# A two-layer encoder step: elementwise work gathered on VectorE, and a 64-row tile spread over two halves of the array

## What was changed

VectorE takes all 31 taps of the conv; POOL's and ScalarE's taps go. `gate(3)` follows tap 22 of group 2, the rotations every eighth tap of group 3. Both layer norms' gains, biases, scale and shift go to VectorE in fused operations (subtract the mean and multiply by the gain; multiply by 1/std and add the bias; add 1 to the scale and multiply by x); POOL's L637 goes. POOL keeps padding copies and the issue of its transfers; its zero fill of result rows is issued after the first gate. The 64-row tile is projected with two weight halves in two column halves of the array (q, k and v: 256 columns each; mix output: 512 each), and ScalarE and VectorE read it out in two pieces. The first modulation's weights come in two loads each, and its first half starts when the first have landed. x is transposed over three pairs of banks, the first two tiles before the columns are ready. In the tail there are three buffers for the mixed rows, and lambda and columns are prepared after all five tiles. SP loads w_ada 2 and 3 of the next layer after the first two tiles' gathers, swaps the first two w_in loads of layer 0, and stores the result tile by tile.

```diff
+XT_BANK = [0, 2, 4, 0, 2]
...
-                        load_ada(0, n)
+                        sp.dma_start(by_k(ADA_SLOTS[0][n])[:, 0:4, :],
+                                     a["w_ada"][0].rearrange("(k p) c -> p k c", p=P)[:, 0:4, n * 512:(n + 1) * 512]).then_inc(ada_first, LANDED)
+                    for n in range(4):
+                        load(ADA_SLOTS[0][n], by_k(ADA_SLOTS[0][n])[:, 4:KD, :],
+                             a["w_ada"][0].rearrange("(k p) c -> p k c", p=P)[:, 4:KD, n * 512:(n + 1) * 512])
...
                     block_passed("s", STREAMED - 2)
+                    for t in range(2):
+                        picks_landed(sp, l, t)
                     load_ada(l + 1, 2)
                     load_ada(l + 1, 3)
-                    for t in range(4):
+                    for t in range(2, 4):
                         picks_landed(sp, l, t)
                     sp.wait_ge(ada_mm, 3 * (l + 1) + 1)
-            sp.dma_start(a["y_prompt"][0].rearrange("(t p) d -> p t d", p=P), x[:, 0:4, :]).then_inc(final_out, LANDED)
-            sp.dma_start(a["y_sample"][0], x[0:DEC, 4, :]).then_inc(final_out, LANDED)
-            sp.wait_ge(final_out, 2 * LANDED)
+            for t in range(TILES):
+                sp.wait_ge(x_done, TILES * (DEPTH - 1) + t + 1)
+                dst = a["y_sample"][0] if t == 4 else a["y_prompt"][0, t * P:(t + 1) * P, :]
+                sp.dma_start(dst, x[0:ROWS[t], t, :]).then_inc(final_out, LANDED)
+            sp.wait_ge(final_out, TILES * LANDED)
...
-                for n in range(4 * l * POOL_TAPS, 4 * (l + 1) * POOL_TAPS):
...
-                        ins = pool.tensor_tensor(pool_sum, pool_sum, scaled[n % 2], ALU.add)
...
+                    pool.wait_ge(glu_done, 1)
+                    pool.dma_start(y_dram[MIN_TILES * TILE:MAX_TILES * TILE, :].rearrange("(n p) d -> p n d", p=P),
+                                   zeros.unsqueeze(1).to_broadcast([P, (MAX_TILES - MIN_TILES) * TILE // P, D])).then_inc(y_zeroed, LANDED)
...
-                pool.wait_ge(bcf_in, 4 * LANDED * (l + 1))
-                seq(pool.tensor_scalar(scale_bc[:, :, :], scale_bc[:, :, :], 1.0, 0.0, ALU.add, ALU.add))
-
...
-                    seq(pool.tensor_tensor(x[0:r, t, :], norm_row[0:r, b, :], ln_g_bc[0:r, :], ALU.mult))
-                    seq(pool.tensor_tensor(x[0:r, t, :], x[0:r, t, :], ln_b_bc[0:r, :], ALU.add))
...
-                    seq(pool.tensor_tensor(h_row[0:r, b, :], x[0:r, t, :], scale_bc[0:r, s, :], ALU.mult))
-                    pool.tensor_tensor(h_row[0:r, b, :], h_row[0:r, b, :], shift_bc[0:r, s, :], ALU.add).then_inc(h_ready, 1)
                     pool.wait_ge(h_ready, TILES * l + t + 1)
                     pool.dma_start(h_dram[t * P:t * P + r, :], h_row[0:r, b, :]).then_inc(h_out[b], LANDED)
...
-                    r, b = ROWS[t], t % 2
-                    seq(pool.tensor_tensor(x[0:r, t, :], mixed[0:r, b, :], ln2_g_bc[0:r, :], ALU.mult))
-                    pool.tensor_tensor(x[0:r, t, :], x[0:r, t, :], ln2_b_bc[0:r, :], ALU.add).then_inc(x_done, 1)
...
-                        n = (4 * l + j) * POOL_TAPS + w
...
-                        A(scaled[n % 2], glu[:, j, c:c + CW], ACT.Copy,
-                          scale=cols[:, 64 + TAPS * j + c:65 + TAPS * j + c]).then_inc(tap_scaled, 1)
...
+                    if l or j:
+                        dve.wait_ge(conv_done, 4 * l + j)
                     V.tensor_scalar(odd_sum, glu[:, j, 1:1 + CW], tap[:, 1:2], None, ALU.mult).then_inc(conv_step, 1)
+                    for w in range(2, TAPS):
+                        dve.wait_ge(conv_step, TAPS * (4 * l + j) + w - 1)
...
-                        if j == 2 and w == 16:
+                        if j == 2 and w == 22:
                             gate(3)
-                        if j == 3 and w % 5 == 3:
-                            rotate(w // 5)
-                    dve.wait_ge(conv_step, DVE_TAPS * (4 * l + j + 1))
-                    seq(V.tensor_tensor(acc, acc, odd_sum, ALU.add))
-                    dve.wait_ge(tap_added, POOL_TAPS * (4 * l + j + 1))
-                    V.tensor_tensor(acc, acc, pool_sum, ALU.add).then_inc(conv_done, 1)
+                        if j == 3 and w % 8 == 4:
+                            rotate(w // 8)
+                    dve.wait_ge(conv_step, TAPS * (4 * l + j + 1))
+                    V.tensor_tensor(acc, acc, odd_sum, ALU.add).then_inc(conv_done, 1)
                     if j in (0, 2):
...
-                    V.tensor_tensor(row.rearrange("p (n c) -> p n c", n=2), pair[b][0:r, :, :],
-                                    gate_bc[0:r, s, :].rearrange("p (n c) -> p n c", n=2), ALU.mult).then_inc(mix_read, 1)
+                    if t < 4:
+                        ins = V.tensor_tensor(row.rearrange("p (n c) -> p n c", n=2), pair[b][:, :, :],
+                                              gate_bc[:, s, :].rearrange("p (n c) -> p n c", n=2), ALU.mult)
+                    else:
+                        for n in range(2):
+                            half, c = slice(n * DEC, (n + 1) * DEC), slice(n * 512, (n + 1) * 512)
+                            ins = V.tensor_tensor(row[:, c], pair[b][half, 0, :], gate_bc[half, s, c], ALU.mult)
+                    ins.then_inc(mix_read, 1)
                     dve.wait_ge(mix_read, TILES * l + t + 1)
-                    statistics(row, r).then_inc(var_done, 1)
                     dve.wait_ge(var_done, TILES * l + t + 1)
-                    layer_norm_tail(row, row, r, std_done, TILES * l + t + 1).then_inc(normed, 1)
+                    seq(V.scalar_tensor_tensor(out=row, in0=row, scalar=mean_var[0:r, 0:1], in1=ln_g_bc[0:r, :],
+                                               op0=ALU.subtract, op1=ALU.mult))
+                    dve.wait_ge(std_done, TILES * l + t + 1)
+                    seq(V.reciprocal(std[0:r, 1:2], std[0:r, 0:1]))
+                    seq(V.scalar_tensor_tensor(out=x[0:r, t, :], in0=row, scalar=std[0:r, 1:2], in1=ln_b_bc[0:r, :],
+                                               op0=ALU.mult, op1=ALU.add))
+                    if t == 0:
+                        dve.wait_ge(bcf_in, 4 * LANDED * (l + 1))
...
+                    seq(V.scalar_tensor_tensor(out=h_row[0:r, b, :], in0=scale_bc[0:r, s, :], scalar=1.0, in1=x[0:r, t, :],
+                                               op0=ALU.add, op1=ALU.mult))
+                    V.tensor_tensor(h_row[0:r, b, :], h_row[0:r, b, :], shift_bc[0:r, s, :], ALU.add).then_inc(h_ready, 1)
...
+                    row = mixed[0:r, t % 3, :]
+                    seq(V.scalar_tensor_tensor(out=row, in0=row, scalar=mean_var2[0:r, b, 0:1], in1=ln2_g_bc[0:r, :],
+                                               op0=ALU.subtract, op1=ALU.mult))
+                    dve.wait_ge(std2_done, TILES * l + t + 1)
+                    seq(V.reciprocal(std2[0:r, b, 1:2], std2[0:r, b, 0:1]))
+                    V.scalar_tensor_tensor(out=x[0:r, t, :], in0=row, scalar=std2[0:r, b, 1:2], in1=ln2_b_bc[0:r, :],
+                                           op0=ALU.mult, op1=ALU.add).then_inc(x_done, 1)
...
                     dve.wait_ge(pick_scaled, TILES * l + t + 1)
-                    row = mixed[0:r, b, :]
+                    row = mixed[0:r, t % 3, :]
...
-                    statistics(row, r).then_inc(var2_done, 1)
+                    statistics(mean_var2[0:r, t % 2, :], row, r).then_inc(var2_done, 1)
                     dve.wait_ge(var2_done, TILES * l + t + 1)
-                    layer_norm_tail(row, row, r, std2_done, TILES * l + t + 1).then_inc(normed2, 1)
-                    if l + 1 < DEPTH and t == 2:
-                        prepare_lambda(l + 1)
-                    if l + 1 < DEPTH and t == 3:
-                        prepare_columns(l + 1)
+                    finish(t)
+                if l + 1 < DEPTH:
+                    prepare_lambda(l + 1)
+                    prepare_columns(l + 1)
...
+                if l == 0 and n == 0:
+                    pe.wait_ge(ada_first, 4 * LANDED)
...
+                    if l == 0 and n == 0 and k == 4:
+                        for s in s4:
+                            weights(s)
...
-                        if hf == 0 and t == 0:
                             pe.wait_ge(cols_ready, l + 1)
-                        if t:
+                        if t > 2:
+                            pe.wait_ge((ht_dve, ht_act)[hf], TILES * l + t - 2)
-                            ins = tr(bank(4 + hf)[:, k * P:k * P + r], x[0:r, t, c0:c0 + P], ident[0:r, 0:r])
+                            ins = tr(bank(XT_BANK[t] + hf)[:, k * P:k * P + r], x[0:r, t, c0:c0 + P], ident[0:r, 0:r])
...
+                def project_rows(out, t, k, s):
+                    rows, flags = h_t[:, k, COL[t]:COL[t] + ROWS[t]], dict(start=(k == 0), stop=(k == KD - 1))
+                    if t < 4:
+                        return mm(out, rows, by_k(s)[:, k, :], **flags)
+                    for hf in range(2):
```

(8 more changed lines are left out.)

128 lines of the change are left out of this document (53 added, 75 removed).

## The program it belongs to

```python
mod = silu(c) @ w_ada + b_ada                 # six parts: shift, scale, gate, twice
h = x * (1 + sc_a) + sh_a
q, k, v, u = split(h @ w_in)                  # q, k, v: 512 columns each, u: 1024
glu = u_a * sigmoid(u_g)
cv = silu(layer_norm(depthwise_conv31(glu) + conv_b))   # 512 channels
o = differential_attention(rope(q), rope(k), v)         # 4 heads
x = layer_norm(ALPHA * x + g_a * (concat(o, cv) @ w_out), ln1_g, ln1_b)
h = x * (1 + sc_f) + sh_f
x = layer_norm(ALPHA * x + g_f * moe(h), ln2_g, ln2_b)  # 16 experts, 2 a row
```

## The kernel as it stood

| | us |
|---|---|
| median of 3 runs | 1747.47 (1746.56 to 1754.83) |
| the profiled execution | 1756.51 |
| its span | 1754.8 |
| TensorE matmul busy | 1290.4 (74%) |
| VectorE busy | 733.4 (42%) |
| POOL busy | 466.4 (27%) |
| ScalarE busy | 430.8 (25%) |

### Profiler output for the unedited kernel

How to read it: one execution, slowest core, us unless ns; L and a number is a source line. 1 busy time by engine, 2 the same in 40 slices (tenths; PEclk the granted TensorE clock), 3 DMA queues, 4 the chain that set the end, 5 groups by cost and what they waited for, 6 DMA issues and landing times.

```text
span 1754.8 us, 31381 instructions
## 1 busy us (share of the span) xinstructions
PE 1290.4 (74%) x12095; PEld 705.4 (40%) x12095; DVE 733.4 (42%) x1371; ACT 430.8 (25%) x998; POOL 466.4 (27%) x470
## 2 busy tenths in 40 slices
...
...
GB/s 340 240 290 166 88 69 13 105 96 39 159 261 300 276 353 407 315 272 399 266 98 192 191 82 69 18 36 165 35 146 168 331 331 240 408 325 138 371 160 54
DMA packets 114231, 351.50 MB, mean 200 GB/s; under 512 B 8814, under 2 KB 9240, under 8 KB 114126
## 3 DMA queue, kind: packets, MB, share of 16 engines
...
## 4 chain that ended last, share of the span: by engine, by line
PE 49%; DVE 25%; DMA 13%; issue 4%; ACT 4%; POOL 2%; SPq 1%; DVEq 1%; POOLq 0%; ACTq 0%
PE pair L1640 15%; PE pair L1451 9%; PE pair L1589 8%; PE pair L1651 6%; DMA reg_m<-h_scratch,slot_now 5%; DVE reg_m L1025 4%; DVE ring L1025 4%; PE pair L1432 2%; PE pair L1548 2%; DVE reg_m L1347 2%; PE pair L1540 1%; DVE reg_m L1350 1%; DMA ring<-in_w_down 1%; DVE ring L1067 1%; DMA reg_w<-in_w_down 1%
## 5 line engine op out<-in xcount | busy, mean ns | idle before, releaser
L1640 PE MATMUL pair<-ring,reg_m 128*32 128x256 f32 x4672 | 275.8, 395 | 67.7 <-DVE reg_m L1315 46.1
L1640 PEld LDWEIGHTS pair<-ring,reg_m 128*32 128x32 f32 x4672 | 158.4, 114 | 181.6 <-issue 95.4
L1320 DVE TENSOR_TENSOR reg_m<-reg_m,pair 128x128 f32<-128x128 f32 x95 | 27.3, 287 | 402.7 <-ACT reg_m L874 402.7
L882 ACT ACTIVATE reg_m<-pair 32x256 f32<-32x256 f32 x380 | 142.9, 376 | 178.8 <-PE pair L1651 117.4
L1451 PE MATMUL pair<-ring,reg_w 128*128 128x512 f32 (+1 forms) x352 | 157.5, 603 | 22.9 <-DVE ring L995 22.9
L666 POOL COPY slot_now<-slot_token 128x1 int32 (+1 forms) x66 | 12.3, 186 | 540.3 <-DVE reg_m L1315 429.1
L1651 PE MATMUL pair<-ring,reg_m 128*32 128x256 f32 x2336 | 134.5, 380 | 17.3 <-DVE reg_m L1324 17.3
L1589 PE MATMUL pair<-ring,reg_m 128*128 128x512 f32 (+1 forms) x320 | 142.0, 605 | 0.0
L1432 PE MATMUL pair<-reg_w,ring 128*128 128x512 f32 x256 | 118.0, 615 | 2.9 <-issue 2.9
L564 POOL TENSOR_TENSOR ring<-ring 128x606 f32<-128x606 f32 x64 | 112.7, 1761 | 14.7 <-ACT ring L739 9.9
L670 POOL DMA_INDIRECT reg_m<-h_scratch,slot_now x95 | 91.8, 966 | 62.6 <-POOL slot_now L666 52.5
...
## 6 DMA issues: line engine op xcount, KB each, us to landing
...
ring<-in_w_up SPq DMA_DIRECT2D x18, 2048.0 KB, 13.2
...
reg_w<-in_w_gate SPq DMA_DIRECT2D x14, 2048.0 KB, 11.3
...
reg_w<-in_w_down SPq DMA_DIRECT2D x14, 2048.0 KB, 11.3
...
```

The source lines that it names most:

```text
L882: ins = A(y_row[b][:, q * Q:(q + 1) * Q], bank(2 + b)[q * TILE:(q + 1) * TILE, 0:Q], ACT.Copy)
L1640: ins = mm(bank(b)[q * TILE:(q + 1) * TILE, 0:2 * P].rearrange("p (s c) -> p s c", s=2), tok_t[b][:, k, :], both[:, :, c:c + P], start=(k ...
```

## A guess before measuring

The prediction took the chain as bound by stages: VectorE slowed by POOL in conv and tails, TensorE waiting for it. Terms summed to 95.2 us off 1756.5, giving 1661.3, 1653 us on the median's scale (5.4% faster), range 1634 to 1684.

## Measured

The edit saved 4.9% of the run time.

| | before | after |
|---|---|---|
| median of the runs, us | 1748.49 (4 runs, 1746.56 to 1754.83) | 1664.89 (4 runs, 1660.74 to 1667.92) |
| the profiled execution, us | 1756.51 | 1663.40 |
| its span, us | 1754.8 | 1660.7 |
| VectorE busy, us | 733.4 | 721.0 |
| POOL busy, us | 466.4 | 186.7 |

The ratio of the times is 0.951, with a 95% interval of 0.948 to 0.955: 4.9% faster, 83.6 us between the medians. Forecast were 1653 us and 5.4%, in a range of 1634 to 1684. Between the two profiled spans lie 94.1 us, where the sum had 95.2. That the two differences are not the same (94.1 and 83.6) is the most instructive part of the result, and the last experiments are about it.

What follows compares the result with a forecast made beforehand.

Steps and rivals of the forecast that it cites:

- A: Conv of layer 0: all taps on VectorE start the q/k/v projection at 144.7 instead of 152.7, 8.0 us less.
- B: q and k projection of layer 0's 64-row tile: two halves run together, 2 x 3.5 = 7.0 us less.
- G: q and k projections of layer 1's 64-row tile in two column halves: 7.0 us less.
- C: Attention of layer 0: V in halves saves 0.9 us, dropping L637 saves 6.5, together 7.4.
- H: Attention of layer 1, V in halves and L637 gone: 7.4 us less.
- V's 0.9: Attention: one quarter's half of the 64-row tile's V counted on the chain, 0.9 us, bounds 0 and 3.5.
- D: Mix output of layer 0: last tile's 13.89 us halved, 6.9 less; moving POOL's four operations gives nothing beyond.
- I: Mix output of layer 1, last tile halved: 6.9 us less.
- E: Transition to layer 1: faster gather, tiles of 8.3 us, transposes back to back; GLU projection 13.2 us sooner.
- F: Conv of layer 1, with no weights in the way: 11.3 us less.
- J: Last tail: 41.7 us of VectorE, then a 256 KB last store, ending at 1734.7 instead of 1754.8: 20.1 less.
- first rival: 64-row tile's column halves run one after the other, losing 29.6 us of gains: 1682 us, chance 0.08.

Runs made afterwards that it cites:

- the last experiments: Among them, unchanged kernels executed again and profiled: the kernel before twice (spans 1745.5 and 1743.4 us), the changed kernel once (1665.4).
- the second profile of the changed kernel: The changed kernel, with unchanged code, profiled in one more execution: a span of 1665.4 us.

## Review

### Why the prediction was right, and where it was not

*A.* The chain that I summed was right; the bound was not quite. I had the second modulation's weights land at 73.29 "whatever the conv does"; they were there at 72.39, and the GLU projection before it started 2.4 us earlier than before, since the transposes over more banks had been done (I had put their effect at nothing). Group 3's sigmoid came at 140.40, not near 145. So 9.9 and not 8.0. Group 3 of the conv ended at 177.7, well ahead of its average, which TensorE now began at 183.76 (198.54 before).

*B and G.* The 7.01 became 3.60, twice a layer, as worked out. B's other 1.5 is TensorE's first group, 20.84 us at a granted clock of 1.00 instead of 22.32 at 0.93. That part is no fixed gain: the second profile of the changed kernel had 0.87 there, and its stage B took 98.5 us instead of 95.5.

*C and H.* Here a step failed, though the profile seemed to bear it out: "L637 goes [...] 6.89 becomes 0.38, **6.5**". The row was real, and the mechanism was right, but I took one execution's row for a fixed price. The runs show a race between two arrivals: POOL's scaling caught VectorE's where it began 0.1 to 0.4 us ahead of it, caught the operation behind it where it began 0.2 later, and missed where it began 0.7 or more later. It costs 4 to 7 us where it is lost and nothing where it is won. V's 0.9 was at its lower bound, nothing. That the two profiles still show 15.1 for the 14.8 of C and H is luck: both catches happened in the profile before, and 3.1 of H's 9.4 are its slower TensorE.

*D and I.* 5.8 and 6.6 for 6.9; that POOL's own operations there were worth nothing was right to 1 or 2 us.

*E, F and J.* 14.4, 10.6 and 20.0 for 13.2, 11.3 and 20.1. VectorE's tile came out as 8.26 for 8.3, the gather as 5.39 for 5.12. TensorE's transposes were faster (all forty records in 6.76 us, where the sum had 9.1), and the evictions were the last of it.

*The MoE.* I had put that "nothing of the change lies there", but the first one was 3.9 longer, 2.6 of it by the granted clock. With the 64-row tile wholly on halves this stage took 358.4 to 360.7 us in eight profiles; with the whole array 355.3, in the kernel before 355.0, 355.7 and 357.9. So some 1 to 5 us of layer 0 were taken back there, by the clock and the gather and not by weights arriving on their own schedule. Why the clock comes later is not shown; the kernel before had it late too in the profile of 357.9, so that the halves are the cause is not shown either.

*The scale.* "0.5% lower, and the result is moved to it by that factor" is the step that cost most: the profiled execution's 9 us over the median were not a factor but what happened in single stages of one execution, two catches (13.1) and a slower TensorE (3.1). The same sum without C's and H's 13.0 is 82.2, to be taken from an execution without catches (1739.1 and 1739.4 of span); measured are 1660.7 and 1665.4, 74 to 79 less. The median of the kernel before lies some 7 us above that catch-free span. I read these 7 as what catches cost on the average, which makes up the 83.6, but the executions behind the median were not profiled, so this is argued and not shown. So the range held, and the forecast was 12 us too low: some 6 because both catches were counted as certain where the median seems to hold about half of them, 3 for the MoE, 2 for V and 3 in D, F, G and I, against some 4 that came in A, B and E. The 2 that are left lie within what executions differ by.

The rivals: the halves ran at the same time (3.60); VectorE's slow pace was POOL's doing (0.76 without it, 1.19 to 1.70 beside its reads); the MoE took back 3 of 94, by another mechanism. The first rival's drain was also counted short: q, k, four quarters of V and the mix output are seven stretches on halves in a layer, so fourteen changes and not eight, 12 us and not 7 at 0.44 each. None of it showed.
